# Half of the products of the branch's first five output tiles from split operands, and the second attention begun one dense step later

## The chip, the cores and the metric

One core of one Trainium2 chip runs the whole program. The metric is the device time of one execution in microseconds.

## The reference

Two transformer layers on x of 512 rows by 1024, all in float32. The part that matters here is in the second layer (a hybrid layer) and its expert stage:

```python
h = rms_norm(x, norm1_g)
z, xbc, dt_raw, q, k, v, g_ssd, g_att = jnp.split(h @ w_in, IN_SPLITS_2, axis=-1)
y_ssd = ssd_branch(z, xbc, dt_raw, ...) @ w_ssd_out          # 2048 -> 1024
y_att = swa_sink_branch(q, k, v, positions, ...) @ w_attn_out
merged = jax.nn.sigmoid(g_ssd) * y_ssd + jax.nn.sigmoid(g_att) * y_att
x = x + merged @ w_out
...
hid = jax.nn.silu(xb @ w_gate_e[e]) * (xb @ w_up_e[e])       # one of 64 experts, top 2 of them per row
return hid @ w_down_e[e]
```

## The kernel before, in words

Five engines run five programs that meet in semaphores: `at("acc", key)` is TensorE's event, `v_out` VectorE's, `a_out` ScalarE's, `p_out` GpSimd's. Each engine runs its own program strictly in order.

Most dense products are made of split operands: a weight part is rounded to its high part on ScalarE (`one_hi`, L2321), VectorE subtracts that from the original to get the low part (`one_lo`, L1379), and `product` (L534 to 536) issues three matmuls: high by high, high by low, low by high. The parts are made in the order of the list `parts` of `weight_plan` (L72), and lie in rings: each part waits until the one three before it in its ring has been read (`p.free`). The list's index counted from part 0 of gs0 is called the index below. "Until n" (`upto`) makes all parts with an index under n.

A raw tile is made otherwise: the unsplit float32 weights times the unsplit YT (`raw_tile`, L983, matmuls on L995). One float32 matmul is two instructions in the trace.

The stretch of the change is the branch of the second layer: y_ssd is eight output tiles so0 to so7 of 128 columns, each a sum over 16 pieces of YT (YT is the branch's result turned, 16 pieces of 128x512). So 0 to 4 are raw tiles, so5 to so7 are made of split operands YH, YL of YT (`branch_high` on ScalarE, `branch_low` on VectorE; YL takes YT's place). Beside them stand the eight gate tiles gs (24 matmuls each, `gate_tile`) and the whole second attention. Two generators are run in turn on TensorE, VectorE and ScalarE by `zipped`: one step of `dense_2`, then one of `attention_2`. The steps are named by number: D1, A1, D2, A2 and so on, the same numbers on the three engines.

TensorE's dense steps: D1 gate tile 0; D2 and D3 the two halves of raw tile 0; D4, D5 gate tiles 1 and 2; then for k = 1 to 4 four steps each: first half of raw tile k, its second half, and the two halves of gate tile k + 2 (12 matmuls each); D22 and D23 are the halves of gate tile 7. Before the change TensorE's attention steps A1 to A4 are empty, A5 has 40 transposes (L1031) and scores(0), A6 scores(1), then in turn a step with the turned shares of pair p (`tt2`, L1065; a "turn") and a step with the product with V of pair p (`o2`, L1077; a "PV step") and scores(p + 2) (L1047).

VectorE's attention: A1 sums 0 and 1 of squared q and k rows (`summed`, L1930) and `turned_by(0)` (norm and rotation, L1937 to 1959); A2 sum 2 and turned_by(1); A3 sum 3 and turned_by(2); A4 turned_by(3). Each turned_by waits for GpSimd's power (L2893, L2896) of its sum. Then copies of the transposes, `maxima` of two heads (L1989 to 1996, ended by L1996) for each scores step, and `shares` (L2002 to 2006) in the step after it. `gated_rows(k)` (L1893) multiplies the gate by tile k and so frees its accumulator bank; all tiles so0 to so4 take the one bank own[1], each waiting for gated_rows of the tile before. gated_rows(0) stands in D5, gated_rows(k) in the step of the raw tile's second half.

ScalarE's attention: squares (L2733) for the sums, copies, `exps` of two heads (L2754, each ended by L2757) beside VectorE's maxima, and the four copies of the turned shares (L2771) in the turn's step; the PV step on TensorE waits for these copies. The output of a PV step is rounded by L2775 and its low part made by VectorE's L2023, ahead of the next maxima.

The expert stage has 32 blocks of 128 slots for 64 experts (END = 31). On TensorE: `gates` (L1301), `hidden` (L1313), `turned_rows` (L1279, which need rows gathered by GpSimd), `downs` (L1330). For blocks up to 29 the gates of block b + 1 stand ahead of hidden and downs of block b. SyncE streams the weights: 4096 columns of gate weights and 2048 of down weights for each expert, in a ring of six experts, each load released by the gates or downs of three blocks before. It issues the down weights of block b - 1 behind the gate weights of block b. GpSimd gathers rows and scatters results; the gather for block 31 is issued behind the scatter of block 28.

What the prediction speaks of in the code:

```python
L985   b, was = banks.take(("so", k), ("v_out", ("gm2", k)), own[1])
L1890  def gated_rows(k): ... # VectorE
L1892      e.wait_ge(*at("acc", ("so", k)))
L1893      e.i.tensor_tensor(MG2[k], MG2[k], ps(("so", k)), ALU.mult)
```

## Time and profile before

| | us |
|---|---|
| median of 3 runs | 2059.25 (2058.33 to 2060.5) |
| the profiled execution | 2059.05 |
| its span | 2056.0 |
| TensorE busy, matmuls | 1977.9 (96% of the span) |
| VectorE busy | 1004.5 (49%) |
| ScalarE busy | 746.0 (36%) |
| GpSimd busy | 220.5 (11%) |

Every row below is a line of the profiled execution. Times are microseconds from the span's start unless marked ns. PE is TensorE, DVE VectorE, ACT ScalarE, POOL GpSimd. Matmuls are pipelined, so the time of one in the trace overlaps the next one's; the distance from start to start is what it costs. A window's row has its bounds and length, then for PE, PEld (weight loads), DVE, ACT and POOL the busy time and the number of instructions, then the granted TensorE clock as a share of 2.4 GHz, the busy share of the DMA engines and GB/s. A timeline's row has the start, the time from the first start to the last end of the instructions that it merges, engine, line, operation, what is written and read, their number, and in brackets the idle time before them with its releaser.

### The profile page before, as it was taken

What the parts mean: (1) busy time and instruction counts of PE and PEld (TensorE: products, weight loads), DVE (VectorE), ACT (ScalarE), POOL (GpSimd) and SP (SyncE); (2) the same over time, 40 slices, a digit from 0 to 9 for tenths busy, and PEclk for the clock granted to TensorE, in tenths of its full rate; (3) what the DMA queues carried; (4) which work ended last, traced back from release to release, by engine and by line L of the source; (5) the groups of instructions that cost most, each with busy time, mean ns of one, the idle gap of its engine ahead of it and who ended that gap; (6) DMA issues with size and microseconds to landing.
All of it is one profiled execution on the core that took longest, in us unless ns stands there. A gap on an engine that the chain in (4) does not pass through costs nothing.

```text
span 2056.0 us, 23309 instructions
## 1 busy us (share of the span) xinstructions
PE 1977.9 (96%) x9524; PEld 1411.7 (69%) x9524; DVE 1004.5 (49%) x1599; ACT 746.0 (36%) x1283; POOL 220.5 (11%) x271
## 2 busy tenths in 40 slices
PE   7999999999999999999999999999999998988888
PEld 6877788888888888888888886678886333323233
DVE  4376533445766642568988738664434211111113
ACT  5343332234444431466555533662333111111110
POOL 2000000002000000201112114110011221111100
PEclk9999999999999999999999999999999999999999
DMA  7331222243222242323332221112279999999998
GB/s 265 106 123 62 79 86 82 103 148 129 103 103 89 96 144 103 131 86 108 128 118 95 94 103 62 42 62 103 101 317 338 416 409 421 421 421 421 422 423 331
DMA packets 64059, 379.90 MB, mean 185 GB/s; under 512 B 13624, under 2 KB 13880, under 8 KB 32464
## 3 DMA queue, kind: packets, MB, share of 16 engines
q1 hardware_dynamic: 45792, 339.23, 42.8%
q0 software_dynamic: 17584, 38.09, 5.3%
q8 instruction: 75, 1.23, 0.2%
q10 hardware_dynamic: 576, 1.09, 0.2%
q14 instruction: 32, 0.26, 0.0%
HBM read 377.80 MB, written 27.89 MB: 197 GB/s over the span
## 4 chain that ended last, share of the span: by engine, by line
PE 76%; DMA 14%; DVE 5%; ACT 1%; SPq 1%; POOL 1%; issue 1%; DVEq 0%; POOLq 0%; ACTq 0%
PE PS L534 19%; PE PS L535 18%; PE PS L536 18%; DMA AR<-in_wexp 12%; PE PS L1301 6%; PE PS L995 3%; PE PS L1330 2%; SPq L3132 1%; DMA AR<-x2d 1%; PE PS L900 1%; DVE AR L1753 1%; PE PS L1047 1%; PE PS L1077 1%; PE PS L1279 1%; DVE rf L1379 1%
## 5 line engine op out<-in xcount | busy, mean ns | idle before, releaser
L534 PE MATMUL PS<-rf,rf 128*128 128x512 f32 (+1 forms) x1944 | 752.8, 387 | 5.3 <-DVE rf L1379 5.3
L536 PE MATMUL PS<-rf,rf 128*128 128x512 f32 (+1 forms) x1944 | 741.9, 382 | 0.0
L535 PE MATMUL PS<-rf,rf 128*128 128x512 f32 (+1 forms) x1944 | 741.2, 381 | 0.0
L1379 DVE TENSOR_TENSOR rf<-AR,rf 128x1024 fp32r<-128x1024 f32 (+1 forms) x228 | 286.0, 1260 | 335.2 <-ACT rf L2321 335.2
L534 PEld LDWEIGHTS PS<-rf,rf 128*128 128x128 f32 x1944 | 366.3, 188 | 81.8 <-DVE rf L1379 7.3
L536 PEld LDWEIGHTS PS<-rf,rf 128*128 128x128 f32 x1944 | 366.0, 188 | 70.6
L535 PEld LDWEIGHTS PS<-rf,rf 128*128 128x128 f32 x1944 | 366.6, 189 | 68.1 <-issue 1.2
L2321 ACT ACTIVATE rf<-AR 128x1024 fp32r<-128x1024 f32 (+1 forms) x228 | 245.2, 1084 | 258.1 <-PE PS L536 202.9
L1301 PE MATMUL PS<-AR 128*64 128x512 f32 x1012 | 266.2, 635 | 48.2 <-DMA AR<-in_wexp 47.9
L1301 PEld LDWEIGHTS PS<-AR 128*64 128x64 f32 x1012 | 81.8, 146 | 222.7 <-issue 154.5
L2246 DVE COPY AR<-PS 128x256 f32<-128x256 f32 x32 | 13.6, 425 | 316.1 <-PE PS L1313 316.1
L1330 PE MATMUL PS<-AR 128*64 128x512 f32 x512 | 116.9, 599 | 1.9 <-ACT AR L2866 0.8
L2860 ACT ACTIVATE AR<-PS 128x256 f32<-128x256 f32 x31 | 11.9, 383 | 282.2 <-PE PS L1301 282.2
L1330 PEld LDWEIGHTS PS<-AR 128*64 128x64 f32 x512 | 34.3, 136 | 61.9 <-issue 55.4
L995 PE MATMUL PS<-AR 128*128 128x512 f32 x160 | 70.7, 596 | 0.0
L3077 POOL DMA_INDIRECT ya<-AR,IA x31 | 31.0, 1001 | 343.9 <-ACT AR L2866 302.4
L1626 DVE SCALAR_TENSOR_TENSOR AR<-PS,AR 128x511 f32<-128x511 f32 (+2 forms) x72 | 53.8, 747 | 19.4 <-ACT AR L2500 17.7
L995 PEld LDWEIGHTS PS<-AR 128*128 128x128 f32 x160 | 29.8, 190 | 35.6 <-issue 35.5
L2893 POOL TENSOR_SCALAR AR<-AR 128x1 f32<-128x1 f32 (+1 forms) x42 | 23.9, 568 | 279.3 <-ACT AR L2473 119.0
L2866 ACT ACTIVATE AR<-PS 128x512 f32<-128x512 f32 x32 | 19.1, 597 | 83.8 <-PE PS L1330 83.8
L2847 ACT ACTIVATE AR<-PS,AR 128x128 f32<-128x128 f32 x128 | 36.5, 368 | 32.8 <-PE PS L1279 27.4
L2549 ACT ACTIVATE AR<-PS,AR 128x512 f32<-128x512 f32 x44 | 34.1, 776 | 38.6 <-PE PS L536 38.6
(349 smaller groups left out, 1802.4 us busy)
## 6 DMA issues: line engine op xcount, KB each, us to landing
AR<-in_wpack SPq DMA_DIRECT2D x123, 1024.0 KB, 5.0
AR<-in_wexp SPq DMA_DIRECT2D x64, 1024.0 KB, 32.3
AR<-in_wexp SPq DMA_DIRECT2D x28, 2048.0 KB, 33.4
AR<-in_wexp SPq DMA_DIRECT2D x26, 1536.0 KB, 32.1
AR<-in_wexp SPq DMA_DIRECT2D x63, 512.0 KB, 20.9
AR<-acud POOLq DMA_DIRECT2D x16, 512.0 KB, 4.8
AR<-ya SPq DMA_DIRECT2D x4, 1024.0 KB, 8.2
bvec<-bv POOLq DMA_DIRECT2D x1, 2560.0 KB, 16.0
```

What stands on the lines that cost most here:

```text
L534: e.i.matmul(o, ws[0], xs[0], start=start, stop=False)
L535: e.i.matmul(o, ws[0], xs[1], start=False, stop=False)
L536: return e.i.matmul(o, ws[1], xs[0], start=False, stop=stop)
L995: m = e.i.matmul(PS[:, b, :], w[:, d, :], YT[:, d, :], start=d == 0, stop=d == 15)
L1301: m = e.i.matmul(PS[CAP * j:CAP * j + CAP, b, :], xt[:, k, CAP * j:CAP * j + CAP], gate_cols(n, 512 * k, 512 * k + 512), start=k == 0, sto ...
L1330: m = e.i.matmul(PS[CAP * j:CAP * j + CAP, b2[hf], :], hd[:, q, CAP * j:CAP * j + CAP], w[:, q, 512 * hf:512 * hf + 512], start=q == 0, st ...
L1379: e.i.tensor_tensor(rounded(p.place + p.width, p.width), src, rounded(p.place, p.width).bitcast(F32), ALU.subtract).then_inc(*tick("w_lo", ...
L1626: e.i.scalar_tensor_tensor(out=y[:, q:512], in0=b[:, 0:512 - q], scalar=cp("conv_w", 24 * (3 - q) + tix), in1=y[:, q:512], op0=ALU.mult, o ...
L2321: e.i.activation(rounded(p.place, p.width), area(p.chunk.place + p.off, p.width), ACT.Copy).then_inc(*tick("w_hi", p.key))
L2549: e.i.activation(y, ps((f"up{s}", j)), ACT.Identity, bias=cp("ffn_b", tix), scale=cp("ffn_w", 88 + tix)).then_inc(*tick("a_out", ("ui", s, ...
L2847: m = e.i.activation(xt[:, 4 + q, :], ps(("xt", blk, 1))[:, 128 * q:128 * q + 128], ACT.Copy, scale=cp("norm2_g", 4 + q))
L3077: e.i.indirect_dma_start(dram["ya"], bass.IndirectOffsetOnAxis(ap=IA[:, 16 + blk:17 + blk], axis=0), YE[:, s, :], None, bounds_check=1023, ...
```

## The change

Two things are changed.

Of so0 to so4 the first eight of the 16 pieces are now made of split operands (24 matmuls), the other eight stay raw. The weights' first halves become parts with a place in the list between the gates' parts, in the order g0, s0, g1, g2, s1, g3, s2, g4, s3, g5, s4, g6, g7, so the third part, g1, is now made where g2 was: in the ring's place that part 3 of kv left. YH and YL of pieces 0 to 7 are made between the q0 and q1 rows (six YH pieces in EX, which is otherwise used by one expert's weights), 8 to 11 in the dense steps, 12 to 15 behind them. The parts are made in other steps: one more stands in D1 (ahead of ScalarE's squares and VectorE's first sums), and one in each of D2, D3 and D5; then in the step of each half of the branch tile. All engines' attention has one empty step more, so the transposes and scores(0) stand in A6, behind D6, the first half of branch tile 1.

In the expert stage blocks 2 to 31 are no longer run one ahead: gates, turned rows of the next block, hidden, downs. SyncE issues a block's down weights directly behind its gate weights. The diff, cut:

```diff
-    fourth = [Chunk("gs0", 0, "t"), Chunk("so0", 0, "r"), Chunk("gs0", 1, "t"), Chunk("so0", 1, "r"), Chunk("so1", 0, "r"),
-              Chunk("gs1", 0, "t"), Chunk("so1", 1, "r"), Chunk("so2", 0, "r"), Chunk("gs1", 1, "t"), Chunk("so2", 1, "t")]
+    fourth = [Chunk("gs0", 0, "t"), Chunk("so0", 0, "h"), Chunk("gs0", 1, "t"), Chunk("so0", 1, "h"), Chunk("so1", 0, "h"),
+              Chunk("gs1", 0, "t"), Chunk("so1", 1, "h"), Chunk("so2", 0, "h"), Chunk("gs1", 1, "t"), Chunk("so2", 1, "t")]
...
-        c.parts = []
-        if c.kind != "r":
+        if c.kind == "h":
+            c.parts = [Part((c.name, 2 * c.half), c, 0, 1024)]
+        else:
             n, w = (2, 1024) if c.kind == "t" else (1, 2048)
             c.parts = [Part((c.name, n * c.half + j), c, w * j, w) for j in range(n)]
-            out_of[c.name, c.half] = c.parts
+        out_of[c.name, c.half] = c.parts
...
-        elif c.name[:2] not in ("ga", "gb", "gc", "gt"):
+        elif c.name == "gs0" and c.half == 0:
+
+            (g0, g1), (g2, g3), (g4, g5), (g6, g7) = (out_of[n, h] for n in ("gs0", "gs1") for h in range(2))
+            s0, s1, s2, s3, s4 = (out_of[f"so{k // 2}", k % 2][0] for k in range(5))
+            parts += [g0, s0, g1, g2, s1, g3, s2, g4, s3, g5, s4, g6, g7]
+        elif c.name[:2] not in ("ga", "gb", "gc", "gt", "gs") and c.kind != "h":
             parts += c.parts
...
-        if c.kind == "r":
+        if c.kind == "h":
             return (("acc", ("so", 2 * int(c.name[2]) + c.half)),)
...
+        EXo = 52624
+        spots += [(EXo + 512 * i, 512) for i in range(6)]
...
-        YH_AT = [(Fo, ("acc", ("qt", 7))), (Fo + 512, ("acc", ("qt", 7))), (GBo, ("v_out", ("fn", 3, 3))),
-                 (GBo + 512, ("v_out", ("fn", 3, 3))), (f + 9216, ("acc", ("s2", 7, 1))), (f + 9728, ("acc", ("s2", 7, 1))),
-                 (f + 14848, ("v_out", ("lg2", 15, 1))), (f + 15360, ("v_out", ("lg2", 15, 1)))]
-        YH_AT += [(f + 10240 + 512 * d, ("acc", ("o2", 7))) for d in range(8)]
-        YH = [rounded(o, 512) for o, _ in YH_AT]
+        YH_AT = [(GBo, ("v_out", ("fn", 3, 3))), (GBo + 512, ("v_out", ("fn", 3, 3))), (Fo, ("acc", ("qt", 7))),
+                 (Fo + 512, ("acc", ("qt", 7))), (f + 9216, ("acc", ("s2", 7, 1))), (f + 9728, ("acc", ("s2", 7, 1))),
+                 (f + 14848, ("v_out", ("lg2", 15, 1))), (f + 15360, ("v_out", ("lg2", 15, 1))),
+                 (f + 10240, ("acc", ("o2", 7))), (f + 10752, ("acc", ("o2", 7)))]
+        YH = [RF[EXo + 512 * d, 512][:, :] for d in range(6)] + [rounded(o, 512) for o, _ in YH_AT]
...
-            def raw_tile(k, u):
-
+            def branch_tile(k, u):
+
+                slot, j = f"so{k // 2}", 2 * (k % 2)
                 if u == 0:
                     b, was = banks.take(("so", k), ("v_out", ("gm2", k)), own[1])
                     e.wait_ge(*at(*was))
-                    c = CHUNK[f"so{k // 2}", k % 2]
-                    e.wait_ge(*at(f"w_in{chunks[c].slot}", c))
-                    e.wait_ge(*at("a_out", ("yt", 3, 3)))
+                    e.wait_ge(*at("w_lo", (slot, j)))
+                    wh, wl = (cut(w, 8) for w in halves(slot, j))
+                    for d in range(8):
+                        e.wait_ge(*at("v_out", ("yl", d)))
+                        m = product(PS[:, b, :], (wh[:, d, :], wl[:, d, :]), (YH[d], YL[d]), d == 0, False)
+                    m.then_inc(*tick("w_read", (slot, j)))
+                    return
                 b = banks.of["so", k]
-                w = cut(raw(f"so{k // 2}", k % 2), 16)
-                for d in range(8 * u, 8 * u + 8):
-                    m = e.i.matmul(PS[:, b, :], w[:, d, :], YT[:, d, :], start=d == 0, stop=d == 15)
-                if u == 1:
-                    m.then_inc(*tick("acc", ("so", k)))
+                c = CHUNK[slot, k % 2]
+                e.wait_ge(*at(f"w_in{chunks[c].slot}", c))
+                e.wait_ge(*at("a_out", ("yt", 3, 3)))
+                w = cut(raw(slot, k % 2), 16)
+                for d in range(8, 16):
+                    m = e.i.matmul(PS[:, b, :], w[:, d, :], YT[:, d, :], start=False, stop=d == 15)
+                m.then_inc(*tick("acc", ("so", k)))
 
             def dense_2():
                 gate_tile(0, (0, 1))
                 yield
-                raw_tile(0, 0)
-                yield
-                raw_tile(0, 1)
+                branch_tile(0, 0)
+                yield
+                branch_tile(0, 1)
                 yield
                 gate_tile(1, (0, 1))
                 yield
                 gate_tile(2, (0, 1))
                 yield
                 for k in range(1, 5):
-                    raw_tile(k, 0)
-                    yield
-                    raw_tile(k, 1)
+                    branch_tile(k, 0)
+                    yield
+                    branch_tile(k, 1)
                     yield
                     gate_tile(k + 2, (0,))
                     yield
@@ -1022,7 +1037,7 @@
                 yield
 
             def attention_2():
-                for i in range(4):
+                for i in range(5):
                     yield
...
-            for blk in range(END - 2):
-                gates(blk + 1)
-                hidden(blk)
-                turned_rows(blk + 2)
-                downs(blk)
-            hidden(END - 2)
-            downs(END - 2)
-            for blk in (END - 1, END):
+            gates(1)
+            hidden(0)
+            turned_rows(2)
+            downs(0)
+            hidden(1)
+            downs(1)
+            for blk in range(2, NBLK):
                 if blk == END:
                     overflow(e, tensor_more, before_end)
                 gates(blk)
-                if blk < END:
-                    turned_rows(END)
+                if blk + 1 < NBLK:
+                    turned_rows(blk + 1)
                 hidden(blk)
                 downs(blk)
...
+            def branch_low(d):
+                e.wait_ge(*at("a_out", ("yh", d)))
+                if d > 7:
+                    e.wait_ge(*at("acc", ("so", 4)))
+                e.i.tensor_tensor(YL[d], YT[:, d, :], YH[d].bitcast(F32), ALU.subtract).then_inc(*tick("v_out", ("yl", d)))
+
+            for d in range(8):
+                branch_low(d)
 
...
+            def ahead3(n):
+                lows.upto(e, PART["gs0", 0] + n)
+
...
             def dense_2():
-                ahead2("gs0", 0, 2)
-                yield
-                yield
-                yield
-                ahead2("gs0", 1, 2)
-                yield
-                ahead2("gs0", 2, 2)
+                ahead3(3)
+                yield
+                ahead3(4)
+                yield
+                ahead3(5)
+                yield
+                yield
                 gated_rows(0)
+                ahead3(6)
                 yield
                 for k in range(1, 5):
-                    n = k + 2
-                    yield
+                    ahead3((7, 9, 11, 13)[k - 1])
+                    yield
+                    if k < 4:
+                        ahead3((8, 10, 12)[k - 1])
                     gated_rows(k)
                     yield
-                    ahead2(f"gs{n // 4}", n % 4, 2)
-                    yield
-                    if k == 4:
-                        for d in range(4):
-                            branch_low(d)
-                    yield
-                ahead2("gs1", 3, 2)
-                for d in range(4, 8):
+                    yield
+                    yield
+                ahead3(14)
+                for d in range(8, 12):
                     branch_low(d)
...
                 turned_by(3)
                 yield
+                yield
                 for t in (1, 3, 9, 5, 7):
...
             over()
-            for blk in range(NBLK):
+            hidden_out(0)
+            hidden(1)
+            turned_rows(2)
+            rows_out(0)
+            hidden_out(1)
+            over_slots()
+            rows_out(1)
+            for blk in range(2, NBLK):
                 if blk == END:
                     overflow(e, vector_more, before_end)
-                if blk >= END - 1:
-                    hidden(blk)
-                if blk == END - 1:
-                    turned_rows(END)
+                hidden(blk)
+                if blk + 1 < NBLK:
+                    turned_rows(blk + 1)
                 hidden_out(blk)
-                if blk < END - 2:
-                    hidden(blk + 1)
-                    turned_rows(blk + 2)
-                if blk == 1:
-                    over_slots()
...
+            def branch_high(d):
+                if d > 5:
+                    e.wait_ge(*at(*YH_AT[d - 6][1]))
+                e.wait_ge(*at("a_out", ("yt", 3, 3)))
+                e.i.activation(YH[d], YT[:, d, :], ACT.Copy).then_inc(*tick("a_out", ("yh", d)))
+
+            for d in range(8):
+                branch_high(d)
...
             def dense_2():
-                ahead2("gs0", 0, 2)
-                yield
+                ahead3(3)
+                yield
+                ahead3(4)
                 gate_s(0)
                 yield
-                yield
-                ahead2("gs0", 1, 2)
+                ahead3(5)
+                yield
                 yield
                 gate_s(1)
-                ahead2("gs0", 2, 2)
+                ahead3(6)
                 gate_s(2)
                 yield
                 for k in range(1, 5):
-                    n = k + 2
-                    yield
-                    yield
-                    ahead2(f"gs{n // 4}", n % 4, 2)
+                    ahead3((7, 9, 11, 13)[k - 1])
+                    yield
+                    if k < 4:
+                        ahead3((8, 10, 12)[k - 1])
+                    yield
+                    yield
+                    gate_s(k + 2)
                     if k == 4:
-                        for d in range(4):
+                        for d in range(8, 12):
                             branch_high(d)
                     yield
-                    gate_s(n)
-                    if k == 4:
-                        for d in range(4, 8):
-                            branch_high(d)
-                    yield
-                ahead2("gs1", 3, 2)
+                ahead3(14)
                 yield
                 gate_s(7)
...
+            hidden(1)
+            turned_rows(2)
+            rows_out(0)
+            rows_out(1)
+            for blk in range(2, NBLK):
...
-                if blk > 3:
-                    downs_in(n - 2)
-                    downs_in(m - 2)
-            for x in range(2 * END - 4, 2 * END - 2):
-                downs_in(x)
+                if blk == 4:
+                    for x in range(6, 10):
+                        downs_in(x)
+                elif blk > 4:
+                    downs_in(n)
+                    downs_in(m)
```

## Rows read from the trace of the kernel before

**Rows 1.** windows of 1100 to 1580 and 1600 to 2000 us, all engines

```profile
1100.00:1580.00 480.00, 477.49 (x2475) 367.15 (x2474) 279.35 (x499) 208.18 (x404) 70.59 (x71) 1.00 0.35 130
1600.00:2000.00 400.00, 354.18 (x1569) 127.04 (x1566) 60.68 (x122) 58.12 (x165) 63.54 (x63) 0.96 1.02 419
```

**Rows 2.** timeline of TensorE, 1229 to 1262 us

```profile
1229.89 13.89 PE L995 MATMUL PS<-AR 128*128 128x512 f32 x32
...
1254.68 4.53 PE L1031 MATMUL PS<-AR 128*128 128x128 f32 x40
1260.08 1.79 PE L1047 MATMUL PS<-AR 64*128 64x128 f32 x16 [0.88 <-DVE AR L1976]
```

**Rows 3.** timeline of TensorE, 1281 to 1320 us

```profile
1296.68 1.75 PE L1077 MATMUL PS<-AR 128*64 128x128 f32 x28
...
1300.07 7.13 PE L995 MATMUL PS<-AR 128*128 128x512 f32 x16
1307.05 1.69 PE L1065 MATMUL PS<-AR 128*128 128x128 f32 x14
...
1311.40 1.75 PE L1077 MATMUL PS<-AR 128*64 128x128 f32 x28
1313.08 1.79 PE L1047 MATMUL PS<-AR 64*128 64x128 f32 x16
...
1317.67 1.69 PE L1065 MATMUL PS<-AR 128*128 128x128 f32 x14
```

**Rows 4.** timeline of VectorE, 1223 to 1256 us

```profile
1225.32 2.87 DVE L1930 TENSOR_REDUCE AR<-AR 128x20 f32<-128x1280 f32 x2
...
1249.30 1.49 DVE L1937 TENSOR_TENSOR AR<-AR 128x1280 f32<-128x1280 f32 x1 [0.26 <-POOL AR L2896]
...
1253.97 1.22 DVE L1379 TENSOR_TENSOR rf<-AR,rf 128x1024 fp32r<-128x1024 f32 x1
1255.11 0.68 DVE L1893 TENSOR_TENSOR AR<-AR,PS 128x512 f32<-128x512 f32 x1
```

**Rows 5.** timeline of ScalarE, 1219 to 1256 us

```profile
1221.03 2.63 ACT L2733 ACTIVATE AR<-AR 128x1280 f32<-128x1280 f32 x2 [6.20 <-DVE AR L1884]
...
1232.90 1.04 ACT L2321 ACTIVATE rf<-AR 128x1024 fp32r<-128x1024 f32 x1
```

**Rows 6.** timeline of GpSimd, 1224 to 1256 us

```profile
1243.22 1.48 POOL L2893 TENSOR_SCALAR AR<-AR 128x20 f32<-128x20 f32 x1
1244.78 4.49 POOL L2896 TENSOR_TENSOR AR<-AR 128x20 f32<-128x20 f32 x1
```

**Rows 7.** timeline of VectorE, 1299 to 1305 us

```profile
1299.71 1.18 DVE L1989 SCALAR_TENSOR_TENSOR AR<-PS,AR 128x384 f32<-128x384 f32 x2
...
1304.60 0.23 DVE L1996 TENSOR_SCALAR AR<-AR 128x4 f32<-128x4 f32 x1
```

**Rows 8.** timeline of ScalarE, 1306 to 1310 us

```profile
1306.87 0.30 ACT L2757 ACTIVATE AR<-AR 128x4 f32<-128x4 f32 x1
1308.01 1.85 ACT L2771 ACTIVATE AR<-PS 128x384 f32<-128x384 f32 x4 [0.84 <-PE PS L1065]
```

**Rows 9.** timeline of VectorE, 1269 to 1271 us

```profile
1269.34 1.60 DVE L2006 TENSOR_SCALAR AR<-AR 128x128 f32<-128x128 f32 x1
```

**Rows 10.** timeline of ScalarE, 1268 to 1269 us

```profile
1268.59 0.30 ACT L2757 ACTIVATE AR<-AR 128x4 f32<-128x4 f32 x1
```

**Rows 11.** timeline of TensorE in the expert stage, 1974 to 2046 us

```profile
1976.45 7.08 PE L1301 MATMUL PS<-AR 128*64 128x512 f32 x30 [2.93 <-DMA AR<-in_wexp]
...
1991.99 8.78 PE L1301 MATMUL PS<-AR 128*64 128x512 f32 x30 [2.78 <-DMA AR<-in_wexp]
...
2022.01 1.09 PE L1279 MATMUL PS<-AR 128*128 128x128 f32 x8 [0.56 <-DMA AR<-h2d,IA]
...
2027.34 7.07 PE L1301 MATMUL PS<-AR 128*64 128x512 f32 x32
```

**Rows 12.** one window of the expert stage, columns as in rows 1

```profile
1990.00:2005.00 15.00, 13.01 (x56) 4.73 (x56) 2.27 (x5) 1.52 (x5) 0.84 (x1) 0.89 1.02 425
```

27 lines of the change are left out of this document (8 added, 19 removed).

## The prediction

> **What bounds the kernel now.** I read the table of windows first. From 1100 to 1580 us TensorE is busy 477.5 of 480 us at a granted clock of 1.00, so what TensorE waits for or is spared there is the end's to keep; from 1600 to 2000 us it is busy 354 of 400 while the DMA engines are at 1.02 and 419 GB/s, so there the stream of expert weights sets the pace [rows 1]. That stream is handed its buffers by TensorE (the first ones by block 0), so a shift of TensorE ahead of 1570 us goes through to the end one for one. Next I read TensorE's timeline in the stretch that changes: the reader is to see no idle time but 0.88 us before the first scores, where VectorE's copies are late [rows 2, 3]. Then the timelines of VectorE, GpSimd and ScalarE in the same stretch, since the change gives them work and moves it, and each of them runs in program order [rows 4 to 10].
>
> **The saving.** The instruction "raw" half is 16 instructions; two halves in a row took 13.89 us, and one between other work 6.98 us (1307.05 less 1300.07). A product of split operands is 3 matmuls: 48 of them run from 1243.78 (1229.89 and 13.89) to 1254.68, 0.227 us each, so 24 take 5.45 us. In place, between other work: the half gate tile between scores and a turn took 4.59 less the scores' 1.71 (1296.68 to 1300.07 is a PV and a scores step, 3.39, of which the PV step is 1.68), so 2.88; 12 more matmuls make 5.59-5.60. The half tile saves 1.39 us (6.98 less 5.59), or at most 1.49 (6.94 less 5.45); I take 1.39 [rows 2, 3]. Five of them: **-6.95 us**.
>
> The rows show 16 instructions for 8 full-precision products and 0.87 us for one product, against 0.68 for three. The Trainium skill (FP8 and Floating Point Precision, TensorE Precision Notes) says that true FP32 makes four passes. Four passes of 0.227 against three would save 1.8 us a half, 9.1 in all; the measured 1.39 is kept.
>
> **The new splits before the attention.** ScalarE rounds and VectorE subtracts eight 128x512 pieces of YT between the q0 and q1 rows. A 128x512 operation took VectorE 0.68 us [rows 4], so they are 5.4 us on either engine. TensorE has 96 matmuls of q1 rows there, 21.8 us, and needs the fourth part of q1, the one that they can delay, only after three quarters of them: nothing. Without that cover it would cost 5 us. SyncE's queue: the load of gs1's first half is released by the low part of gs0 part 3, some 5 us later than before, and its first reader stands behind exps(1) on ScalarE, 18 us after that: nothing, or a few us if the load took that long.
>
> **The first wait.** On TensorE, D6 (branch tile 1, first half) now stands ahead of the transposes, and takes the bank of branch tile 0, which VectorE's gated_rows(0) frees. That is queued on VectorE behind turned_by(3). So the added step doesn't give turned_by(3) more time; it puts one more instruction behind the same release. When is it? Before, turned_by(3) began at 1249.30 (0.26 after GpSimd) and ended at 1254.06, with gated_rows(0) of 0.69 behind it [rows 4]. Now (a) the third part, gs0 part 1, lies where kv part 3 lay, so ScalarE's rounding of it waits for the end of the kv rows (1229.9 less 5.45, 1224.45) and is ahead of both squares. Rounding 1.04 and one square 1.31 make 1226.8, and the first sum, which began at 1225.32, is 1.5 later [rows 4, 5]. (b) VectorE has a low part of 1.22 ahead of each of the next two sums. Before, one turn (4.76) and one sum (1.44) just filled GpSimd's 6.05 (1.48 and 4.49, with gaps, 1243.22 to 1249.27), so both 1.22 come on top: 2.4 [rows 4, 6]. turned_by(3) ends at 1254.06 + 3.9 = 1258.0, gated_rows(0) at 1258.6, D6 begins at 1258.7. TensorE is free at 1254.68 less 1.39, 1253.3. Wait: **+5.4 us**. Bounds: 1.5 if VectorE's chain isn't later at all; 5.4 is what the order on the engines gives, and I take it.
>
> **The waits at the PV steps.** Each branch tile k has four dense steps: A (first half), B (second half), C and D (half gate tiles), and one attention step follows each. Before, the scores of an odd pair stood ahead of B, a turn and C; now they stand ahead of C, a turn and D. TensorE's way from an odd PV step to the next one is then 1.68 (PV) + 4.59 (scores, half gate) + 4.35 (turn, half gate, 1307.05 to 1311.40) = 10.62 us [rows 3]. The other engines' way from the same start: VectorE ended the second pair's maxima at 1304.83, ScalarE the exponents at 1307.17, which is 10.49 after the PV step of 1296.68, and the four copies of the turned shares, behind them in ScalarE's order, take 1.85 more [rows 7, 8]. So the next PV step can begin after 12.38: a wait of 1.76, where the raw half (6.98 in place of 2.88) hid it before. That is so at k = 2, 3 and 4: **+5.3 us**. The other half of the period has A and B between scores and PV and hides the same chain. Bounds: nothing if the copies went ahead of the exponents (the order excludes it), 1.8 each as worked out.
>
> At k = 1 it is more, as everything is pressed together: scores(0) starts at 1258.7 + 5.45 + 5.40 (transposes and the wait for copies, 1254.68 to 1260.08) = 1269.5, 9.4 later than before. VectorE ends shares(1) at 1280.3 and ScalarE exps(1) at 1278.3 [rows 9, 10]. The next low part (its rounding 1.04 is behind exps(1)) ends at 1281.6, gated_rows(1) at 1282.2, two maxima (5.12) at 1287.3, the last exponents (2.34) at 1289.7, the copies at 1291.5. TensorE is there at 1269.5 + 1.71 + 6.98 + 4.59 + 4.35 = 1287.1. Wait: **+4.4 us**; 1.8 from below, if the low part were done in time.
>
> **The clock.** After 2.93 us of idle time the gate products of an expert block took 7.08 us; after 2.78 us those of the next took 8.78, and the granted clock of that stretch was 0.89, part of it at 1.2 GHz in place of 2.4 [rows 11, 12]. Ahead of 1580 us no idle time was over 0.88 and the clock was 1.00. Two waits of 4 to 5 us are longer than those: I take the price once, 1.7 us (8.78 less 7.08): **+1.7 us**; none from below, five times from above.
>
> **The expert blocks.** The loop is no longer run one block ahead, and SyncE issues a block's down weights right behind its gate weights. TensorE's work for a block then takes 7.08 (or 8.78) for the gates and 5.33 from the turned rows to the next gates (2022.01 to 2027.34), 12.4 to 14.1 us in a row, still under the 15.5 us from one block's gates to the next (1976.45 to 1991.99) [rows 11]. The bytes ahead of block 30's gates are the same, so these come at the same place in the stream. Block 29's gate weights come 2 MB (5 us at 419 GB/s) later, and its work ends about 2 us ahead of block 30's: cover that is thin but there. What goes is the 0.56 us for which the turned rows of the last block waited for gathered rows [rows 11], since downs(28), their release, isn't behind gates(29) any more: **-0.56 us**. Without the cover the tail would be later by what block 29 overruns, some 2 us.
>
> **Sum.** -6.95 + 5.4 + 5.3 + 4.4 + 1.7 - 0.56 = +9.3 us. The profiled execution took 2059.05 us (span 2056.0): 2068.3. The median of the runs shown is 0.2 above it, so 2068.5.
>
> **Rivals.** Rival 1 is the other side: TensorE never waits. Its place is the release of branch tile 0's bank; its price is all four waits and the clock. 2059.25 - 6.95 - 0.56 = 2051.7. For it: TensorE was never late but for 0.88 us, and VectorE has idle time. Against it: it holds only if gated_rows(0) ends by 1253.3 and the four copies within 10.6 us of an odd PV step, and before the change, with less work ahead, these took 1255.8 and 12.3. Chance 0.12.
> Rival 2: the first wait comes, the PV waits don't (ScalarE's copies overlap in a way that I misread). 2051.7 + 5.4 + 1.7 = 2058.8. Chance 0.08.
> Rival 3: the PV waits come, and the first is only 1.5. 2068.5 - 3.9 = 2064.6. Chance 0.10.
> Rival 4: the clock falls at each of the five waits, 4 x 1.7 more: 2075.3. For it: a wait of 2.78 us had that price; against it: one of 2.93 had none, and three of the five are 1.8 [rows 11]. Chance 0.10. The Trainium skill (TensorE: Matmul & The Clock Gate, Part 1) says that an idle array falls back to 1.2 GHz and that work brings the full clock back; the rows agree with it for some waits and not for others.
>
> **How the numbers follow.** The forecast, 2068.5 (its own range 2065 to 2072), has 0.60. Of no change a measurement of this kernel can tell 0.2%, 4.1 us, so 2055.1 to 2063.4 is the same. Faster: rival 1 and a little of rival 2, 0.14. Same: the rest of rival 2 and the low edges of rival 3 and of the forecast, 0.10. Slower: 0.76. The range is 2056 to 2073: it leaves out rival 1 and most of rival 4.
>
> **What would show it.** In the changed kernel: split products of 5.45 us where L995 stood (a saving of 1.4 each); TensorE idle 5 us ahead of the split half of branch tile 1, released by VectorE's gated product; TensorE idle before every second PV step, released by ScalarE's copies, 4 us the first time and 1.8 then; a PEclk under 1.00 behind the long waits; no wait for gathered rows near the end, and a DMA share of 1.0 up to 2020 us. I am wrong if gated_rows(0) isn't behind turned_by(3), or if the PV steps follow the half gate tiles without a gap.

## The result, and the profile after

The changed kernel took 2071.89 us (median of 4 runs, 2070.25 to 2074.69) beside 2058.79 us of the kernel before on the same chip (4 runs, 2057.88 to 2060.5): ratio 1.0070, 95% interval 1.0058 to 1.0082. That is 13.1 us more. The forecast was 9.3 us more, 2068.5. The median alone lies under the high end of the range, 2073; the ratio applied to the 2059.25 us of the times shown gives 2073.7, past it. The direction was right and the size 4 us short.

The windows of [rows 1] in the changed kernel, same columns (TensorE busy, its weight loads, VectorE, ScalarE, GpSimd, granted clock, DMA share, GB/s):

```profile
1100.00:1580.00 480.00, 463.43 (x2411) 369.56 (x2410) 281.78 (x484) 207.68 (x400) 68.22 (x68) 0.99 0.34 124
1600.00:2000.00 400.00, 356.52 (x1580) 128.19 (x1578) 62.36 (x124) 58.84 (x166) 65.93 (x65) 0.97 1.01 418
```

TensorE is busy 14.1 us less of the first 480, and the mean granted clock, 1.00 before, is 0.99. Its timeline, rows with idle time ahead and what ended it in brackets, against [rows 2, 3]:

```profile
1181.62 0.47 PE L542 MATMUL PS<-rf,rf 128*128 128x512 f32 x1 [0.88 <-ACT AR L2698]
...
1259.16 0.80 PE L542 MATMUL PS<-rf,rf 128*128 128x512 f32 x1 [4.94 <-DVE AR L1918]
1259.76 0.63 PE L543 MATMUL PS<-rf,rf 128*128 128x512 f32 x1
...
1267.23 4.53 PE L1046 MATMUL PS<-AR 128*128 128x128 f32 x40
...
1288.24 0.66 PE L1080 MATMUL PS<-AR 128*128 128x128 f32 x4 [0.99 <-DVE AR L2009]
...
1294.36 2.54 PE L1092 MATMUL PS<-AR 128*64 128x128 f32 x28 [2.69 <-ACT AR L2798]
1296.82 2.62 PE L1062 MATMUL PS<-AR 64*128 64x128 f32 x16
1299.38 0.51 PE L542 MATMUL PS<-rf,rf 128*128 128x512 f32 x1
...
1305.08 1.69 PE L1080 MATMUL PS<-AR 128*128 128x128 f32 x14
...
1325.85 1.75 PE L1092 MATMUL PS<-AR 128*64 128x128 f32 x28 [1.58 <-ACT AR L2798]
```

The reader is to see, from the top: a wait of 0.88 us at the first row of q1, which the forecast had at nothing; 4.94 us ahead of D6, ended by gated_rows(0) (L1918), with matmuls of 0.63 us behind it in place of 0.39; at k = 1, 0.99 us inside the first turn (a bank, freed by the maxima) and 2.69 us ahead of the first PV step; the PV and scores steps behind it at 2.54 and 2.62 us in place of 1.75 and 1.79 (from start to start 5.02 us for the two, in place of 3.40); a split half in place at 5.70 us (1299.38 to 1305.08); and 1.58 us ahead of the next odd PV step, with 1.60 and 1.58 at the two after it. The stretches at the lower clock (PEclk is the last column but two). In the first row TensorE has been idle since the end of D5, and the clock is at its lower level before it starts again:

```profile
1258.00:1259.00 1.00, 0.00 (x0) 0.00 (x0) 1.00 (x3) 0.00 (x0) 0.00 (x0) 0.50 0.00 0
1257.00:1268.00 11.00, 8.84 (x32) 7.16 (x33) 4.35 (x9) 0.13 (x1) 0.00 (x0) 0.69 0.27 95
1294.00:1300.00 6.00, 5.64 (x47) 4.67 (x48) 2.37 (x4) 4.07 (x5) 0.53 (x1) 0.72 0.00 0
```

VectorE and ScalarE at the places that release TensorE:

```profile
1176.74 4.26 ACT L2687 ACTIVATE rf<-AR 128x512 fp32r<-128x512 f32 x8
1180.90 2.04 ACT L2698 ACTIVATE AR<-PS 128x512 f32<-128x512 f32 x4
```

```profile
1253.76 1.49 DVE L1956 TENSOR_TENSOR AR<-AR 128x1280 f32<-128x1280 f32 x1 [1.40 <-POOL AR L2923]
...
1258.43 0.68 DVE L1918 TENSOR_TENSOR AR<-AR,PS 128x512 f32<-128x512 f32 x1
```

On ScalarE the eight roundings of YT stand ahead of the four q0 copies, which free the banks that q1 takes. On VectorE turned_by(3) begins at 1253.76 (1249.30 in [rows 4]) and gated_rows(0) runs right behind it.

### The profile page after: what moved, and what is told of

Its sections match the earlier page's. It is cut to its first block, busy times and chain, and to the rows that moved or that the text cites. A ratio compares the mean times of both kernels' runs of the same rounds, so it can differ in the third digit from the quotient of the medians.

```text
span 2069.7 us, 23377 instructions
## 1 busy us (share of the span) xinstructions
PE 1978.0 (96%) x9564; PEld 1420.4 (69%) x9564; DVE 1011.1 (49%) x1604; ACT 750.6 (36%) x1288; POOL 221.0 (11%) x271
## 4 chain that ended last, share of the span: by engine, by line
PE 71%; DMA 13%; DVE 9%; ACT 3%; POOL 2%; SPq 1%; issue 1%; POOLq 0%; DVEq 0%; ACTq 0%
PE PS L542 18%; PE PS L544 18%; PE PS L543 18%; DMA AR<-in_wexp 11%; PE PS L1316 6%; PE PS L1345 2%; SPq L3159 1%; DMA AR<-x2d 1%; PE PS L908 1%; PE PS L1011 1%; POOL AR L2923 1%; DVE rf L1393 1%; DVE AR L1767 1%; PE PS L1092 1%; POOL AR L2920 1%
## 5 line engine op out<-in xcount | busy, mean ns | idle before, releaser
L542 PE MATMUL PS<-rf,rf 128*128 128x512 f32 (+1 forms) x1984 | 769.6, 388 | 11.2 <-DVE rf L1393 5.4
L544 PE MATMUL PS<-rf,rf 128*128 128x512 f32 (+1 forms) x1984 | 757.7, 382 | 0.0
L543 PE MATMUL PS<-rf,rf 128*128 128x512 f32 (+1 forms) x1984 | 757.2, 382 | 0.0
L1393 DVE TENSOR_TENSOR rf<-AR,rf 128x1024 fp32r<-128x1024 f32 (+1 forms) x233 | 292.2, 1259 | 340.3 <-ACT rf L2342 340.3
L542 PEld LDWEIGHTS PS<-rf,rf 128*128 128x128 f32 x1984 | 374.1, 189 | 91.6 <-issue 8.2
L544 PEld LDWEIGHTS PS<-rf,rf 128*128 128x128 f32 x1984 | 374.1, 189 | 72.9
L543 PEld LDWEIGHTS PS<-rf,rf 128*128 128x128 f32 x1984 | 374.4, 189 | 70.5 <-issue 1.2
L2342 ACT ACTIVATE rf<-AR 128x1024 fp32r<-128x1024 f32 (+1 forms) x233 | 250.5, 1083 | 272.8 <-PE PS L544 213.5
L2262 DVE TENSOR_TENSOR AR<-AR,PS 128x256 f32<-128x256 f32 x31 | 13.0, 421 | 313.3 <-ACT AR L2887 313.3
L3075 POOL DMA_INDIRECT AR<-h2d,IA x31 | 31.9, 1030 | 233.9 <-PE PS L1328 196.8
L2273 DVE COPY AR<-PS 128x512 f32<-128x512 f32 x32 | 22.1, 692 | 62.6 <-PE PS L1345 62.6
```

What stands on the lines that cost most here:

```text
L542: e.i.matmul(o, ws[0], xs[0], start=start, stop=False)
L543: e.i.matmul(o, ws[0], xs[1], start=False, stop=False)
L544: return e.i.matmul(o, ws[1], xs[0], start=False, stop=stop)
L1393: e.i.tensor_tensor(rounded(p.place + p.width, p.width), src, rounded(p.place, p.width).bitcast(F32), ALU.subtract).then_inc(*tick("w_lo", ...
L2342: e.i.activation(rounded(p.place, p.width), area(p.chunk.place + p.off, p.width), ACT.Copy).then_inc(*tick("w_hi", p.key))
L3075: e.i.indirect_dma_start(XB[:, s, :], None, dram["h2d"], bass.IndirectOffsetOnAxis(ap=IA[:, 128 + blk:129 + blk], axis=0), bounds_check=51 ...
```

## The experiments

Fourteen kernels ran, and the kernel before and the changed one once more each. The differences below are medians against the kernel before on the same chip; a ratio beside one can make it up to 1.3 us more or less (e_four_steps: 5.9 us by the medians, 7.2 by the ratio). "To the experts" is TensorE's time from the end of a 0.43 us wait near 1143 us, which all these kernels have, to the first expert gates; it leaves out what differs between executions earlier and later.

| kernel | edit | against before, us | to the experts, us |
|---|---|---|---|
| before, and again | | 0 | 425.9, 425.7 |
| changed, and again | | +13.1 | 438.9, 438.9 |
| a_old_experts | changed, old expert loop | +13.5 | 439.1 |
| b_new_experts | before, new expert loop | -0.2 | 426.2 |
| f_release_early | gated_rows(0) one step earlier | +4.7 | 429.7 |
| e_four_steps | attention after 4 steps | +5.9 | 433.1 |
| g_balanced | order A, C, B, D | +27.0 | 452.6 |
| h_rel_bal | f and g | +21.7 | 445.1 |
| i_spread_splits | early splits spread | +13.6 | 436.8 |
| j_all_three | f, g, i | +20.2 | 446.7 |
| k_balanced2 | g with gated_rows(k) moved too | +8.4 | 433.2 |
| l_rel_bal2 | f and k | +0.1 | 424.2 |
| m_all2 | f, k, i | +0.4 | 424.4 |
| n_six_steps | m, attention after 6 steps | +8.3 | 433.7 |
| o_six_old_experts | n, old expert loop | +9.0 | 435.3 |
| r_part_later | m, one part split later | +0.5 | 427.6 |

**The expert loop alone, and its absence.**

> The changed kernel with the loop over the expert blocks as it was before, on all four engines: gates one block ahead, down weights issued two blocks later. It tells how much of the +13 us is the expert part. The prediction's theory: the new loop saves 0.56 us, so without it 2072.4 us. Rival, from the two traces (from the start of the first expert gates to the end the changed kernel took 1.1 us more): the new loop costs about 1 us, so 2070.8. A second rival: the extra time in the expert stage comes from the state in which the attention stage hands it over and not from the loop, so the loop alone changes nothing or saves its 0.56.

> The kernel before with the changed loop over the expert blocks alone; branch and attention as before. The prediction's theory: 0.56 us less, 2058.3, with no wait for gathered rows at the last block. Rival: the loop itself costs about 1 us, 2060: block 30's gates begin later because the down weights of each block are issued ahead of the next gate weights.

Ratios: a_old_experts 1.0065 (1.0048 to 1.0082), b_new_experts 0.9998 (0.9988 to 1.0008). So the 13 us sit in the branch and the attention, and the loop is worth -0.2 us with an interval of some 2 us on either side: the forecast's -0.56 is neither shown nor excluded, a cost of 2 us is.

**The first wait.** f_release_early, VectorE's dense_2:

```diff
                 ahead3(5)
                 yield
-                yield
                 gated_rows(0)
+                yield
                 ahead3(6)
```

> The changed kernel with one instruction moved: VectorE's gated_rows(0), which frees the bank of branch tile 0, stands one dense step earlier, so ahead of turned_by(3). The prediction's theory: TensorE's 4.9 us ahead of branch tile 1 go, since this was a wait for a bank behind turned_by(3), and the transposes, now 5.5 us later in TensorE's order than where it waited, find turned_by(3) done (it ended near 1258.5, they are reached at 1259.8). With the wait the half clock behind it goes (2.7 us). 2071.9 - 4.9 - 2.7 = 2064.3; with the clock not tied to the wait 2067.0. Rival: VectorE's chain (turned rows, then maxima and shares) bounds the stage, and the time turns up as a longer wait at the transposes or at the first PV step: less than 1.5 us gained.

Ratio 1.0022 (1.0013 to 1.0032), 2062.33 beside 2057.59: 8.4 us less than the changed kernel, forecast 7.6. VectorE, TensorE, and two windows:

```profile
1252.45 0.68 DVE L1918 TENSOR_TENSOR AR<-AR,PS 128x512 f32<-128x512 f32 x1
1253.92 1.49 DVE L1956 TENSOR_TENSOR AR<-AR 128x1280 f32<-128x1280 f32 x1 [0.79 <-POOL AR L2923]
```

```profile
1254.23 0.40 PE L542 MATMUL PS<-rf,rf 128*128 128x512 f32 x1
...
1259.82 4.53 PE L1046 MATMUL PS<-AR 128*128 128x128 f32 x40
1265.22 1.14 PE L1062 MATMUL PS<-AR 64*128 64x128 f32 x10 [0.88 <-DVE AR L1996]
...
1286.93 0.33 PE L1092 MATMUL PS<-AR 128*64 128x128 f32 x2 [2.71 <-ACT AR L2798]
```

```profile
1243.00:1264.00 21.00, 21.00 (x113) 17.73 (x112) 19.35 (x35) 5.43 (x9) 9.54 (x3) 1.00 0.29 99
1280.00:1300.00 20.00, 16.46 (x104) 12.61 (x105) 13.60 (x28) 17.09 (x50) 2.94 (x2) 1.00 0.00 1
```

gated_rows(0) now runs in a gap in which VectorE waited for GpSimd anyway, turned_by(3) begins as late as before the edit, and TensorE is busy 21.00 of 21.00 us: D6 covers the rest of turned_by(3). The waits at k = 1 are the same, but both half-clock stretches are gone, the second too, though its wait of 2.71 us is still there. To the experts it is 9.2 us less (438.9 to 429.7): 4.94 of wait, 2.48 of clock behind that wait (D6 took 8.07 us from start to start, 1259.16 to 1267.23, and 5.59 here, 1254.23 to 1259.82), and 1.62 of the second stretch. That the second stretch hangs on the first wait isn't shown: g_balanced had a first wait of 4.93 us and no half clock behind its 2.69 us at the first PV step, and m_all2, further down, had the half clock there without a first wait.

**One step later, undone.** e_four_steps: range(4) in TensorE's attention_2, and one yield less on VectorE and ScalarE.

> The changed kernel with the second attention begun after four dense steps again on all three engines; the split half tiles, the early splits and the new order of the low parts stay. The prediction's theory: the four waits ahead of the PV steps (3.7 in all at the first, 1.6 at each of the next three) come from the half gate tiles C and D alone standing between them, and go with the shift, as does the second half-clock stretch (1.6): -10 us; a first wait stays, now ahead of the transposes, for the end of turned_by(3), of about 4.3 in place of 4.9. So about 2061. Rival: the PV waits come from the added splits on ScalarE and VectorE, whichever dense tiles stand between; then they stay and the time is within 2 us of the changed kernel's.

Ratio 1.0035 (1.0021 to 1.0050), +5.9 us; forecast some +2.

```profile
1258.22 7.17 PE L1046 MATMUL PS<-AR 128*128 128x128 f32 x37 [4.00 <-DVE AR L1978]
...
1288.34 1.75 PE L1092 MATMUL PS<-AR 128*64 128x128 f32 x28 [1.43 <-ACT AR L2796]
1303.90 1.75 PE L1092 MATMUL PS<-AR 128*64 128x128 f32 x28 [1.79 <-ACT AR L2796]
```

The wait moved to the transposes, which wait for turned_by(3) itself (L1978), with the half clock behind it (7.17 us for 37 of them, where all 40 took 4.53). The PV waits shrink from 8.4 us in all to 4.8 (these two, and 0.66, 0.66 and 0.21 further on), they don't go. On the side with D and A between the PV steps TensorE's way is 13.5 us (1318.65 to 1332.19). On ScalarE a sigmoid with its table load stands ahead of the copies there:

```profile
1329.16 1.28 ACT L2717 ACT_TABLE_LOAD   x1
1330.46 0.60 ACT L2717 ACTIVATE AR<-PS 128x512 f32<-128x512 f32 x1
1330.95 1.85 ACT L2796 ACTIVATE AR<-PS 128x384 f32<-128x384 f32 x4
```

The copies end at 1332.80, 14.15 us after the PV step began. With a raw half of 6.98 us TensorE's way would be some 14.8 us, an estimate from these rows, and cover that; with the split half it isn't covered. So the rival had a part too: which steps stand between is one thing, that one of them is 1.3 us shorter another.

**The order of the dense steps.** g_balanced, TensorE's dense_2:

```diff
                     branch_tile(k, 0)
                     yield
-                    branch_tile(k, 1)
-                    yield
                     gate_tile(k + 2, (0,))
                     yield
+                    branch_tile(k, 1)
+                    yield
```

> The changed kernel with TensorE's dense steps of branch tiles 1 to 4 in another order: first half, half gate tile, second half, half gate tile (A, C, B, D in place of A, B, C, D). Same work, same attention steps. The theory: the 1.6 us ahead of the PV steps at k = 2, 3 and 4 come from C and D alone standing between the PV steps (10.6 us against a chain of 12.3 on the other engines); with A, C and with B, D between them the ways are 13.5 and 14.8 us, both long enough, so 4.8 us go; the 3.7 us at k = 1 stay, since the same four dense steps stand between the first scores and the first PV step; 4.9 us ahead of D6 and its clock stay. So 8.3 us above the kernel before. Rival: ScalarE and VectorE are short of time over the whole period (splits added), and the waits only move: 12 to 13 us above, as the changed kernel.

> The balanced order of g_balanced and the early gated_rows(0) of f_release_early together. If the two are independent: f_release_early stood 4.7 us above the kernel before, the order takes 4.8 off, so 0 (within 1 us of the kernel before). Rival: with TensorE 9 us earlier and no slack in its order, VectorE's and ScalarE's chains show up as new waits at the transposes or the scores, and the time stays 2 us or more above.

Ratios 1.0134 (1.0117 to 1.0151) and 1.0106 (1.0089 to 1.0123). A clear miss, and not by the rival. TensorE in g_balanced:

```profile
1287.31 0.55 PE L1080 MATMUL PS<-AR 128*128 128x128 f32 x3 [0.48 <-DVE AR L2009]
1289.82 0.65 PE L1080 MATMUL PS<-AR 128*128 128x128 f32 x4 [1.96 <-DVE AR L2009]
1295.93 1.75 PE L1092 MATMUL PS<-AR 128*64 128x128 f32 x28 [2.69 <-ACT AR L2798]
1321.31 1.01 PE L1080 MATMUL PS<-AR 128*128 128x128 f32 x7 [1.05 <-DVE rf L2043]
1324.27 0.66 PE L1080 MATMUL PS<-AR 128*128 128x128 f32 x4 [1.96 <-DVE AR L2009]
```

3 us inside each turn from k = 2 on (2.4 at k = 1), for a low part (L2043) and VectorE's maxima. I had moved branch_tile(k, 1) a step later on TensorE and left gated_rows(k), which waits for it, where it was on VectorE; the low part and the maxima stand behind it. VectorE at k = 2:

```profile
1319.96 0.69 DVE L1918 TENSOR_TENSOR AR<-AR,PS 128x512 f32<-128x512 f32 x1 [6.36 <-PE PS L1011]
```

It is the first wait over again. k_balanced2 moves gated_rows(k) as well, one yield later on VectorE, and l_rel_bal2 adds the early gated_rows(0):

> g_balanced again, with VectorE's gated_rows(k) moved to the third dense step as well, since the second half of branch tile k is TensorE's third dense step in this order. In g_balanced it still stood in the second, where it had to wait for a tile that TensorE finished a step later, with shares and maxima queued behind it, and TensorE then waited inside the turn (3.0 us a period) and before the PV step (1.1 to 2.7). The theory: with it moved, the four PV-step waits at k = 2 to 4 go as g_balanced was to show: 4.8 us less than the changed kernel, 8.3 above the kernel before. Rival: half gate tiles and branch halves alternated are too little work for the other engines whatever the place of gated_rows: 13 us above or more.

> The early gated_rows(0) with the balanced order of k_balanced2. If the two are independent, 4.7 - 4.8 = 0 us against the kernel before, at most the 3.7 us of waits at k = 1 left in the attention. Rival: new waits in TensorE's order, 2 us or more above.

Ratios 1.0036 (1.0023 to 1.0049), +8.4 us with 8.3 forecast, and 1.0000 (0.9991 to 1.0009), +0.1 with 0. TensorE in k_balanced2, with no brackets from the second PV step on:

```profile
1292.99 2.17 PE L1092 MATMUL PS<-AR 128*64 128x128 f32 x28 [2.71 <-ACT AR L2798]
...
1308.08 1.75 PE L1092 MATMUL PS<-AR 128*64 128x128 f32 x28
...
1322.80 1.75 PE L1092 MATMUL PS<-AR 128*64 128x128 f32 x28
```

So the three waits of 1.6 us came from C and D standing alone between the PV steps, and the first wait and these are independent.

**The q0 copies.** i_spread_splits takes the early branch_high and branch_low out of one block and puts two behind each ahead("q1", u); m_all2 has this beside l_rel_bal2's edits, j_all_three beside those of h_rel_bal.

> The changed kernel with the eight early roundings of YT (ScalarE) and their low parts (VectorE) no longer in one block ahead of the q0 copies but two behind each part of q1. The trace of the changed kernel shows TensorE idle for 0.88 us at the first row of q1, released by ScalarE's q0 copies, which stood behind eight roundings (4.3 us). The theory: that wait goes and nothing else changes, 12.2 us above the kernel before in place of 13.1. Rival: VectorE's chain ahead of D6 isn't tied to TensorE's q rows, and the wait ahead of D6 grows by what is saved: 13.1.

> The changed kernel with all three: early gated_rows(0), balanced order, spread splits. If each is worth what the single kernels show (9.1 us with its clock, 4.8, 0.9), 1.5 us below the kernel before, with 3.7 us of waits at k = 1 left. Rival: the gains overlap and it ends 1 to 3 us above.

> l_rel_bal2 with the early splits spread behind the parts of q1 (0.9 us in the traces). If all are additive 1 us below the kernel before. Rival: 0 to 3 us above it.

i_spread_splits: 1.0064 (1.0047 to 1.0081), +13.6; j_all_three 1.0096 (1.0079 to 1.0113), with g_balanced's fault in it; m_all2 0.9999 (0.9990 to 1.0008), +0.4. In all three traces the wait at q1 is gone, and the way to the experts of i_spread_splits is 2.0 us shorter than the changed kernel's; 0.7 of that is the clock behind the first wait, where D6 took 7.40 us in place of 8.07. The run times don't show it: 0.9 us is less than these intervals, so the wait's cause is shown and its price in the total isn't. In m_all2 a half-clock stretch behind the k = 1 wait took 1.5 us (3.13 us from the PV step's start to the next step's, in place of 1.68), which l_rel_bal2's trace lacks.

**The wait at k = 1.**

> m_all2 with the second attention begun after six dense steps on all three engines. In l_rel_bal2 and m_all2 TensorE still waits 0.4 us inside the first turn and 2.7 us before the first PV step, and from the start of scores(0) to the start of the first PV step they took 21.1 us (1264.37 to 1285.49), the changed kernel 21.7. The theory: that chain on VectorE and ScalarE (two maxima, shares, exponents, two maxima, exponents, copies) takes 21 us whatever TensorE does, and 18.4 us of TensorE's work stand in it; with six steps it is B, D, A (15.7) in place of C, B, D (12.8), so 2.9 of the 3.1 us go. At the end no dense step is left between the last turn and the last PV step, where TensorE waits about 2 us for ScalarE's copies. Net 1 us less than m_all2 (2057.7), 2056.7. Rival: the low part and rounding that VectorE and ScalarE do in the same steps move along and the wait stays, 2059 with the new one at the end.

> m_all2 (five steps) with the rounding and the low part of gs1 part 0 (1.04 us on ScalarE, 1.21 us on VectorE) taken four dense steps later, to the first step of k = 2; in m_all2 that low part stands between shares(1) and the maxima of the second pair. The theory, after six steps failed: the wait ahead of the first PV step (2.7 us) is the end of the chain maxima, exponents, copies, and everything that stands in this chain in program order adds to it one for one. So the wait falls by 1.2 to 1.5 us, and the 0.4 us inside the first turn go: 1.2 to 1.6 us less up to the first expert gates, 2056.3 against 2057.7 of m_all2, just below the kernel before. Rival: VectorE wasn't what ended last there (ScalarE's table load, the banks), or the two parts in one step at k = 2 make a new wait of the same size: nothing gained.

n_six_steps: 1.0038 (1.0024 to 1.0052), +8.3 us where -1 was expected. From scores(0) to the first PV step it took 22.5 us, not 21, and 0.9 of the 2.7 us went. New waits came: 1.38 us ahead of scores(0) in place of 0.88, 1.11 in the transposes, and 5.56 ahead of a later PV step. ScalarE there:

```profile
1374.31 1.28 ACT L2717 ACT_TABLE_LOAD   x1
1375.61 0.60 ACT L2717 ACTIVATE AR<-PS 128x512 f32<-128x512 f32 x1
1376.10 2.17 ACT L2687 ACTIVATE rf<-AR 128x512 fp32r<-128x512 f32 x4
1378.18 1.83 ACT L2798 ACTIVATE AR<-PS 128x384 f32<-128x384 f32 x4
```

A sigmoid with its table load (1.9 us) and four roundings of YT (2.1) stand ahead of the copies, and TensorE had only two half gate tiles between these PV steps: a way of 10.6 us against a chain of 12.3 and 4.0 more, which is the 5.6. Shifting all engines by a step changes on each of them what stands ahead of what.

r_part_later (no ahead3(8) at k = 1 on VectorE and ScalarE, so the next call takes that part too): 1.0001 (0.9992 to 1.0010), +0.5.

```profile
1284.02 2.23 PE L1092 MATMUL PS<-AR 128*64 128x128 f32 x28 [2.20 <-ACT AR L2796]
1298.49 0.51 PE L542 MATMUL PS<-rf,rf 128*128 128x512 f32 x1 [2.09 <-ACT AR L2796]
```

```profile
1297.12 2.36 DVE L1393 TENSOR_TENSOR rf<-AR,rf 128x1024 fp32r<-128x1024 f32 x2 [3.31 <-ACT rf L2341]
```

From scores(0) to the first PV step 19.99 us in place of 21.12, and no wait in the turn: the low part of 1.21 us did stand in the chain. But the part is now late where it is used. TensorE's wait of 2.09 ends 0.15 us after the first of the two low parts can (1297.12 and 1.22), which waited for a rounding that stands behind the exponents on ScalarE. (The row names ScalarE's copies as the releaser; the low part fits the time better.) So the theory of the chain held nearly in full (1.13 us of 1.2 to 1.5), its rival too, and nothing was gained: in this trace the way to the experts is 3.2 us longer than m_all2's, with the new wait and half the clock behind both.

**The expert stage.**

> n_six_steps with the loop over the expert blocks as before. TensorE reaches the first expert gates 2 to 3 us earlier than the kernel before in l_rel_bal2 and m_all2, and the end is the same. Theory 1: the new loop has no part in that; same time as n_six_steps within 1 us, and from the first gates to block 30's gates 444 to 446 us as with the new loop. Theory 2: the new loop loses the gain in the stream; then 2 us less than n_six_steps.

> The kernel before, profiled once more. In the first 20 us from the first expert gates the DMA engines moved 5.6 MB in the kernel before, and 4.8 to 5.0 MB in the four kernels whose clock is halved for 6.8 us there in place of 3.4 us. Theory 1: which stretch it is changes from execution to execution of the same kernel, and with it 1 to 2 us up to block 30's gates. Theory 2: it belongs to the kernel; the stretch is 3.4 us again and 5.6 MB, and 442.9 us from the first gates to block 30's.

> The changed kernel, profiled once more. Theory 1 of p_before_again: the time from the first gates to block 30's (445.6 us) may come out between 443 and 447. Theory 2: 445.6 again, within 0.5. Both: 4.9 us and 8.2 us for D6's wait and product, the half clock behind the wait at the same place, since these follow from the order of the work alone.

o_six_old_experts 1.0040 (1.0027 to 1.0054), 0.7 us above n_six_steps, and from the first gates to block 30's both took 445.0 us: with the attention at six steps the loop made no difference that can be measured (theory 1). p_before_again took 2055.58 us and q_after_again 2072.15. The changed kernel's waits came again within 0.03 us (4.93, 0.98, 2.71, 1.60, 1.59, 1.58), with the half clock at both places. The first 20 us from the first expert gates, same columns as above; in order the kernel before, before again, changed, changed again, l_rel_bal2:

```profile
1569.80:1589.80 20.00, 19.79 (x126) 9.32 (x123) 7.24 (x42) 5.88 (x14) 3.12 (x3) 0.91 0.77 281
```

```profile
1568.41:1588.41 20.00, 19.10 (x130) 9.25 (x129) 8.03 (x43) 6.21 (x16) 3.13 (x3) 1.00 0.77 289
```

```profile
1582.42:1602.42 20.00, 19.67 (x125) 9.21 (x123) 7.16 (x41) 5.89 (x14) 3.16 (x3) 0.91 0.76 281
```

```profile
1582.68:1602.68 20.00, 19.34 (x114) 8.44 (x113) 7.08 (x40) 5.51 (x13) 3.14 (x3) 0.83 0.68 246
```

```profile
1567.02:1587.02 20.00, 19.33 (x114) 8.39 (x112) 6.84 (x40) 5.51 (x13) 3.14 (x3) 0.83 0.70 249
```

The clock there was 0.91 and 1.00 in two executions of one kernel, 0.91 and 0.83 in two of the other. At 0.83 the engines moved 246 to 249 GB/s in place of 281 to 289, 0.8 MB less in 20 us, or 1.8 us at the 418 GB/s of the stage. That this delay is handed on isn't shown: from the first gates to block 30's it took 442.9 and 442.4 us in the two executions of the kernel before, and 445.6 and 446.0 in the two of the changed one. So one kernel's two executions are 0.5 us apart, and not the 1 to 2 us of theory 1.

The loop isn't the cause of the 3 us between the kernels either. The same way took 444.2 us in b_new_experts (new loop), but 445.3 in a_old_experts and 445.0 in o_six_old_experts (old loop). Behind block 30's gates the changed kernel took 41.7 us to the end and the kernel before 43.3 (gates of 7.09 us in place of 8.78, no wait for gathered rows). From the first expert gates to the end it was 486.2 and 485.4 us in the kernel before and 485.3 in b_new_experts; of the fifteen traces with the changed branch, e_four_steps and g_balanced had 485.3 and 485.9, the other thirteen 487.3 to 489.5, with either loop (changed 487.3 and 487.6, a_old_experts 488.4, l_rel_bal2 487.7). So a longer expert stage goes with the changed branch, in most traces, and not with the loop. What makes it longer stays open.

## Why the prediction came out short

| term | forecast | in the trace of the changed kernel |
|---|---|---|
| five half tiles | -6.95 | -6.6 (1.3 each; 1.4 at k = 1, by D6 in f_release_early) |
| early splits | 0 | +0.88 |
| first wait, D6 | +5.4 | +4.94 |
| k = 1 | +4.4 | +3.68 (0.99 and 2.69) |
| PV steps, k = 2 to 4 | +5.3 | +4.55 (1.58, 1.60, 1.58, less 0.21 that was there before) |
| clock | +1.7 | +4.1 (2.48 and 1.62) |
| not placed in a wait | | +1.4 |
| to the experts | +9.85 | +13.0 |
| expert loop | -0.56 | -0.2 by b_new_experts, within 2 us; the stage took 1.1 us more than before |

**What held.** The mechanism of the long waits: the one ahead of D6 and those ahead of the PV steps are at the place, at the engine and with the releaser that the working named. At k = 1 a part of the wait (0.99 us) stands one step earlier than it said, inside the turn, for VectorE's maxima. VectorE's chain ahead of D6 was forecast to end at 1258.6 and ended at 1259.1. That gated_rows(0) behind turned_by(3) is the cause, and not the late turned_by(3) itself, is shown by f_release_early; that C and D alone can't hide the chain, by k_balanced2.

**The step that failed: the clock, taken once at 1.7 us.** The price was read from the expert stage, where the gates of a block took 8.78 in place of 7.08 us [rows 11, 12]. Behind the wait of 4.94 us D6 took 8.07 us from start to start and in f_release_early, without the wait, 5.59: 2.48 us. In the five other traces with a wait of 4.93 us there it took 7.40 to 8.22. A second stretch followed behind the wait at k = 1, where PV and scores took 5.02 in place of 3.40: 1.62 us. So the term was 4.1 us. The forecast gave rival 4 a price of 1.7 each time and a chance of 0.10; what came was one long price and one short. Between the 0.43 us wait and the first expert gates all the traces have nine waits of 4.0 to 5.6 us, and each was followed by half the clock (1.2 in place of 2.4 GHz); of thirteen waits of 2.69 to 2.72 us seven were and six not, in nearly equal kernels (l_rel_bal2 not, m_all2 yes). The Trainium skill (TensorE: Matmul & The Clock Gate, Part 1) says that an idle array falls back to 1.2 GHz; that agrees with all the long waits, and with some of the short ones.

**The second miss: the early splits, priced at nothing.** The working looked for who reads the splits (q1's fourth part, well covered) and not for what ScalarE had to do behind them: the q0 copies, which free q1's banks. The step said that without cover it would cost 5 us, and the cover it named was the right one for VectorE. The cost was a wait of 0.88 us, and i_spread_splits takes the wait away.

**The half tile was nearly right, with a row misread.** The sum took 48 matmuls of split operands from 1243.78, where the row of the two raw halves (13.89 us) has its last end. The next matmul starts earlier:

```profile
1243.22 0.79 PE L534 MATMUL PS<-rf,rf 128*128 128x512 f32 x1
```

From start to start two raw halves in a row took 13.33 us and the 48 matmuls 11.46. In the changed kernel a split half in place takes 5.70 us, not 5.59, and saves 1.28 to 1.30 at k = 2 to 4; at k = 1 it saves 1.4 (7.07 before, 5.59 for D6 in f_release_early, less 0.08 that the raw half there took longer). The Trainium skill (FP8 and Floating Point Precision, TensorE Precision Notes) says four passes for true FP32, by which an estimate was 1.8 us a half; the measured 1.3 decides. Another slip is smaller: 10.49 and 1.85 are 12.34 and not 12.38, which makes the PV waits 5.2 and not 5.3.

**A gain wasn't passed on.** The working let a shift of TensorE ahead of 1570 us go through to the end one for one. For the losses that held within 3 us. l_rel_bal2 and m_all2 reached the experts 1.7 and 1.5 us earlier than the kernel before and ended 0.1 and 0.4 us later. Whether the old loop would have kept that gain wasn't run: o_six_old_experts tests the loop where there is none.

The waits themselves came 1.9 us shorter than forecast in sum, so the clock, the q0 copies and the half tiles (3.7 us) were partly paid for by another error. The remaining 1.4 us is in no single wait. About 1.0 of it lies around the waits: their times count from the end of the matmul ahead, and where nothing waits that end overlaps the next start. So 0.26 goes in the q1 rows, 0.15 ahead of D6, 0.3 at k = 1 and about 0.1 in each period of k = 2 to 4. The other 0.4 is in the dense work behind the attention (151.9 us for 666 matmuls in e_four_steps, 151.45 for as many before, their one wait left out). Its cause is open.

## What to carry to other kernels

Before an instruction is moved on one engine, list what stands behind it on the other engines in program order, and what its release frees: one 0.68 us multiplication behind the wrong neighbour cost 8.4 us here, and the same slip cost 19 us in g_balanced. Where an order interleaves two lists of steps, each pair of steps that must hide a chain of 12 us needs 12 us of work; alternating long and short steps (A, C, B, D) hid it where A, B, C, D did not. A saving in a covered stage is worth what is left after the cover is recounted: even corrected (l_rel_bal2, 1.7 us shorter to the experts), the split halves gave no gain in the time that could be measured.

## What the runs showed of the hardware

A wait ahead of TensorE can cost more than its length: 4.94 us of waiting was followed by 2.5 us lost at the lower clock, and in the five other traces with this wait by 1.8 to 2.6 us. A wait of 2.7 us was followed by such a stretch in seven cases of thirteen, so a single trace doesn't tell its price. And the same kernel's granted clock over one stretch of 20 us, at the head of a stage bound by DMA, was 0.91 in one execution and 1.00 or 0.83 in another, with 35 to 40 GB/s less at 0.83, which a comparison of two single traces would put down to the change.
